# A two-layer hybrid decoder trunk: conditioning columns of layer 1 computed in another part of the kernel

**Trace summary.** How to read it: one execution, slowest core, us unless ns; L and a number is a source line. 1 busy time by engine, 2 the same in 40 slices (tenths; PEclk the granted TensorE clock), 3 DMA queues, 4 the chain that set the end, 5 groups by cost and what they waited for, 6 DMA issues and landing times.

```text
span 2501.4 us, 32892 instructions
## 1 busy us (share of the span) xinstructions
PE 2397.1 (96%) x13077; PEld 2075.4 (83%) x13077; DVE 1936.2 (77%) x2130; ACT 1158.6 (46%) x1504; POOL 174.0 (7%) x120
## 2 busy tenths in 40 slices
PE   2599999999999999999999999999999999999998
PEld 2599988888888888888879998888888888888886
DVE  7889897888898888889886578778789565655657
ACT  0264475545534434434436446655543443443442
POOL 0002100010011011011010120001001101101001
PEclk9999999999999999999999999999999999999999
DMA  9998477877898898998866536678788655656653
GB/s 387 392 339 297 144 268 240 306 278 265 291 339 312 290 346 304 317 315 313 298 202 177 155 118 194 227 260 286 252 285 303 187 191 191 190 187 193 186 193 118
DMA packets 205053, 633.78 MB, mean 253 GB/s; under 512 B 20236, under 2 KB 20964, under 8 KB 203620
## 3 DMA queue, kind: packets, MB, share of 16 engines
q1 hardware_dynamic: 200320, 614.80, 72.2%
q0 software_dynamic: 3008, 16.32, 1.7%
q10 hardware_dynamic: 1572, 0.56, 0.1%
HBM read 629.50 MB, written 2.10 MB: 252 GB/s over the span
## 4 chain that ended last, share of the span: by engine, by line
PE 90%; DVE 6%; issue 1%; DMA 1%; ACT 1%; SPq 0%; DVEq 0%; ACTq 0%
PE PS L1658 46%; PE PS L1684 17%; PE PS L1686 8%; PE PS L1626 8%; PE PS L1667 4%; PE PS L1640 2%; DVE ACC L1082 2%; DMA RAW<-in_w_ada 1%; DVE WL L1091 1%; PE PS L1715 1%; PE PS L1558 1%; PE PS L1591 1%; DVE CV L1298 0%; DVE ACC L985 0%; PE PS L1847 0%
## 5 line engine op out<-in xcount | busy, mean ns | idle before, releaser
L1091 DVE TENSOR_TENSOR WL<-RAW,WH 128x1024 fp32r<-128x1024 f32 (+1 forms) x800 | 993.8, 1248 | 446.4 <-ACT WH L686 445.4
L686 ACT ACTIVATE WH<-RAW 128x1024 fp32r<-128x1024 f32 (+1 forms) x800 | 831.8, 1044 | 1082.0 <-PE PS L1658 555.1
L1684 PE MATMUL PS<-HT,WH 128*128 128x512 f32 x1792 | 632.5, 398 | 0.0
L1686 PE MATMUL PS<-HT,WL 128*128 128x256 f32 x1792 | 502.5, 280 | 0.0
L1684 PEld LDWEIGHTS PS<-HT,WH 128*128 128x128 f32 x1792 | 336.5, 188 | 82.3 <-issue 0.5
L985 DVE SCALAR_TENSOR_TENSOR ACC<-ADR,CT,ACC 128x1024 f32<-128x1024 f32 x300 | 392.1, 1307 | 11.7 <-DMA ADR<-in_w_ada 9.8
L1658 PE MATMUL PS<-WH,T2h 128*128 128x512 f32 x1208 | 374.2, 391 | 0.0
L1658 PE MATMUL PS<-WL,T2h 128*128 128x512 f32 x1208 | 372.2, 389 | 0.0
L1658 PE MATMUL PS<-WH,T2l 128*128 128x512 f32 x1208 | 371.9, 389 | 0.0
L1686 PEld LDWEIGHTS PS<-HT,WL 128*128 128x128 f32 x1792 | 338.4, 189 | 0.7 <-issue 0.5
L1658 PE MATMUL PS<-WH,HT 128*128 128x512 f32 x1024 | 289.8, 396 | 0.0
(11 more groups left out here) (297 smaller groups left out, 2046.2 us busy)
## 6 DMA issues: line engine op xcount, KB each, us to landing
RAW<-in_w SPq DMA_DIRECT2D x512, 512.0 KB, 4.0
ADR<-in_w_ada SPq DMA_DIRECT2D x320, 512.0 KB, 5.5
RAW<-in_w_in SPq DMA_DIRECT2D x192, 512.0 KB, 3.8
RAW<-in_w_ada SPq DMA_DIRECT2D x64, 512.0 KB, 15.8
RAW<-in_w_out SPq DMA_DIRECT2D x64, 512.0 KB, 5.0
RAW<-in_w_in SPq DMA_DIRECT2D x32, 264.0 KB, 2.6
GB<-in_b_ada POOLq DMA_DIRECT2D x8, 512.0 KB, 7.6
LNG<-in_ln_g POOLq DMA_DIRECT2D x4, 1024.0 KB, 7.7
```

Of the source, the lines that this page charges most:

```text
L686: act.activation(WH[:, wh_slot(layer, n), 0:w], RAW[:, k, 0:w], ACT.Copy).then_inc(hi_done.sem, 1)
L1091: tt(WL[:, k, 0:w], RAW[:, k, 0:w], WH[:, wh_slot(layer, n), 0:w].bitcast(F32), ALU.subtract).then_inc(lo_done.sem, 1)
L1684: mm(bank(p, j)[:, :], WH[:, wh, cols], HT[:, kt, :, :], start=kt == 0, stop=False, skip_group_check=True)
L1686: ins = mm(bank(p, j)[:, SEQ:2 * SEQ], WL[:, wl, cols], HTh[:, kt, :], start=False, stop=kt == KT - 1, skip_group_check=True)
```

**Old kernel.**

- median time: 2500.45 us
- profiled execution, its own time: 2503.25 us
- its span: 2501.4 us
- TensorE matmul busy: 2397.1 us (96%)
- VectorE busy: 1936.2 us (77%)
- ScalarE busy: 1158.6 us (46%)
- GpSimd busy: 174.0 us (7%)
- chain that ended last, TensorE / VectorE: 90% / 6%
- granted TensorE clock, mean: 0.994

**Reference program.**

```python
cond = jax.nn.silu(c)
for l in range(DEPTH):                                   # DEPTH = 2, x is 256 x 2048
    ada = (cond @ w_ada[l] + b_ada[l])[:, None, :]       # w_ada[l]: 2048 x 12288 f32
    sh_m, sc_m, g_m, sh_f, sc_f, g_f = jnp.split(ada, 6, axis=-1)
    h = x * (1.0 + sc_m) + sh_m
    y = hybrid_mixer(h, ...)     # h @ w_in (2048 x 6672), three head groups, @ w_out
    x = layer_norm(ALPHA * x + (1.0 + g_m) * y, ln_g[l, 0], ln_b[l, 0])
    h = x * (1.0 + sc_f) + sh_f
    y = jnp.square(jax.nn.relu(h @ w1[l])) @ w2[l]       # D_FF = 8192
    x = layer_norm(ALPHA * x + (1.0 + g_f) * y, ln_g[l, 1], ln_b[l, 1])
```

**Patch.** Groups 18 to 21 (layer 1's feed-forward shift and scale) are computed in the mixer of layer 1, at the same units as groups 6 to 9 are in layer 0. Group 16 now runs over units 93 to 106. Groups 12 to 15 are spread over more units of layer 0's feed-forward part, which ends its conditioning at unit 364. `turned` is built over both layers: groups 18 and 19 stay in it, 20 and 21 (due at 50 and 92) leave it.

```diff
 ADA_PLAN = [[(6, 0, 18), (7, 19, 34), (8, 35, 50), (9, 75, 92), (4, 93, 106), (5, 107, 134),
-             (10, 144, 172), (11, 173, 195), (12, 196, 220), (13, 221, 248), (14, 249, 266),
-             (15, 267, 292), (18, 293, 315), (19, 316, 340), (20, 341, 364), (21, 365, 392)],
-            [(16, 80, 106), (17, 107, 134), (22, 144, 172), (23, 173, 195)]]
+             (10, 144, 172), (11, 173, 195), (12, 196, 248), (13, 249, 292), (14, 293, 340),
+             (15, 341, 364)],
+            [(18, 0, 18), (19, 19, 34), (20, 35, 50), (21, 75, 92), (16, 93, 106), (17, 107, 134), (22, 144, 172),
+             (23, 173, 195)]]
...
-        turned = [q for q, _, due in sorted(ADA_PLAN[0], key=lambda x: x[2]) if q % 12 // 2 not in (2, 5)
-                  and due not in (50, 92)]
+        turned = [q for plan in ADA_PLAN for q, _, due in plan if q % 12 // 2 not in (2, 5) and due not in (50, 92)]
```

**Estimate beforehand.** The prediction took TensorE to bound the kernel wherever the change acts and summed 2500.45 - 3.1 + 1.5 + 6.1 + 2 to about 2507 us, 8 in 10 between 2500 and 2514; slower by over 0.2% had chance 0.63.

**Outcome.** Change in run time: +0.44%.

The changed kernel takes 2511.68 us (median of five runs, 2506.39 to 2512.63), the kernel before 2500.33 us beside it. The ratio is 1.0044, 95% interval 1.0033 to 1.0055: slower by 11.3 us. The traced executions were 2512.40 us for the changed kernel and 2503.25 us for the kernel before, which is 2.9 us above that kernel's median; so the two traces differ by 9.2 us and not by 11.3.

A forecast was written before the change was run, and what follows sets the result against it.

The forecast's parts named there:

- Time freed in the feed-forward part: Layer 0's feed-forward part: TensorE busy throughout, so thinning VectorE and DMA frees nothing; four fewer transposed groups save 3.1 us.
- Price of the transposed sums in the mixer: Layer 1's mixer: two of the four moved groups come back as transposed sums on TensorE, plus 1.5 us.
- Price of the column sums: Layer 1's mixer: two groups summed by single-column matmuls, 16 weight loads of 192 ns each, 3.1 us per group, plus 6.1 us.
- the way to the other side: Layer 1's mixer: column sums fill TensorE's gaps at half cost, no wait gained; 2502 us, no change (within 0.2%: chance 0.33).
- It fits: Layer 1's mixer: VectorE can take 64 more passes, 82 us, since layer 0 runs this load at 88.46 us of 100.
- 2 us for new waits: Layer 1's mixer: may gain layer 0's waits of TensorE on VectorE (1.5, 1.0, 0.9 us); 2 us added.

**Why the prediction was right in direction and too small.**

**The main cause.** The change puts 64 VectorE passes of 1.28 us into layer 1's mixer, where VectorE has little room, and TensorE then waits for VectorE. With those passes cut to 8 of 1024 columns, and loads and TensorE work left as they were, the kernel took 2499.61 us against 2511.68 us for the changed kernel and 2501.45 us for the kernel before: the whole loss was gone. In the changed kernel's trace TensorE loses 13.0 us to the kernel before in that mixer, and they can be booked as

- 5.9 us of new waits of TensorE for VectorE (2.5, 1.0, 1.5 and 0.9 us), less 1.3 us by which an older wait shrank,
- 3.4 us for two falls of the granted clock to its lower level behind the waits of 2.5 and 1.5 us (0.79 over 8 us and 0.72 over 6 us, 1.7 us each),
- 5.0 us for the four sums on TensorE.

This adds up to 13.0 us. Layer 0 gives 3.2 us back. The first two parts, 8.0 us, are those that went with the thin passes; that run fell by 12.1 us, and of the rest 2.8 us are a lower clock that its trace has for less time elsewhere, and 1.3 us stay unassigned. The third part is read off the timeline and not shown by a run: with the column sums cut to one of eight the kernel took 2512.48 us, no less, and in its trace TensorE waited 1.4 us longer for VectorE.

**Time freed in the feed-forward part is worth nothing but TensorE's share: right.** The prediction said that TensorE is busy throughout layer 0's feed-forward part with much or little on VectorE. VectorE's work from 1000 to 1100 us fell from 86.46 to 72.83 us and TensorE stayed at 100. What was gained is four transposed sums: 3.2 us measured, 3.1 predicted.

**Price of the transposed sums in the mixer, 1.5 us for two: right.** In the timeline of the changed kernel a sum by eight transposes takes 0.79 us until the next matmul starts.

**Price of the column sums, 6.1 us for two: too large.** For a sum by single-column matmuls it multiplied 16 weight loads by their 192 ns. The changed kernel's timeline shows that instructions overlap:

```profile
1411.32 1.04 PE L1568 MATMUL PS<-K,ACC 128*128 128x128 f32 x8
1412.11 0.48 PE L1667 MATMUL PS<-HT,WH 128*128 128x256 f32 x2
...
1468.83 1.84 PE L1551 MATMUL PS<-K,ACC 128*128 128x1 f32 x16
1470.54 0.48 PE L1667 MATMUL PS<-HT,WH 128*128 128x256 f32 x2
```

From the first instruction of a sum to the next matmul it is 0.79 us transposed and 1.71 us by columns, so two column sums take 3.4 us, not 6.1. Of that, group 20's at unit 50 cost nothing net: the delay from unit 41 to 68 grew by 0.02 us, since TensorE had waited for VectorE around there before anyway. The prediction named this as the way to the other side, together with no new wait; the first half came true for one of the two groups, the second did not.

**"It fits", with 2 us for new waits: the step that failed.** It compared busy shares over 100 us: layer 0 ran the same conditioning at 88.46 us of 100 on VectorE with TensorE at 98.15. Those were the microseconds 200 to 300, behind layer 0's first pass. For the like stretch of layer 1, 1400 to 1500 us, it was right: VectorE 88.22 us, TensorE 99.03 us. But layer 1's first pass also scales the residual, eight instructions or 9.8 us that layer 0 lacks, and there VectorE came to 96.03 us, from 1300 to 1400 us. The changed kernel's timeline of VectorE shows what a late VectorE does:

```profile
1354.34 1.22 DVE L1243 TENSOR_TENSOR X<-X,LNB 128x1024 f32<-128x1024 f32 x1
1355.48 1.28 DVE L985 SCALAR_TENSOR_TENSOR ACC<-ADR,CT,ACC 128x1024 f32<-128x1024 f32 x1
1356.67 1.22 DVE L1091 TENSOR_TENSOR WL<-RAW,WH 128x1024 fp32r<-128x1024 f32 x1
1357.81 1.28 DVE L985 SCALAR_TENSOR_TENSOR ACC<-ADR,CT,ACC 128x1024 f32<-128x1024 f32 x1
1359.01 3.49 DVE L1091 TENSOR_TENSOR WL<-RAW,WH 128x1024 fp32r<-128x1024 f32 x3
...
1366.49 1.22 DVE L1091 TENSOR_TENSOR WL<-RAW,WH 128x1024 fp32r<-128x1024 f32 x1
1367.63 1.22 DVE L1010 TENSOR_REDUCE TOTAL<-PS 128x8 f32<-128x1024 f32 x1
1368.88 0.17 DVE L1013 TENSOR_TENSOR ADA<-TOTAL,PT 128x8 f32<-128x8 f32 x1
```

No row has idle time before it. The last one, in program order behind all the others, writes the conditioning columns (ADA) that TensorE needs before it may go on with the unit that comes three after the sum. TensorE had issued that sum at 1360.11 us and had stopped when the result came (next view). With the residual scaling cut to 8 of 512 columns that wait and the fall of the clock behind it were gone, and the kernel took 2507.10 us against 2511.68, so 4.6 us of the loss came from this one meeting of group 18 with the residual scaling. With groups 18 and 19 computed in layer 0's feed-forward part again it took 2505.59 us, 6.1 us less. The wait of 1.5 us, at 1580 us, shows the same picture: from 1540 to 1580 us VectorE has 38.81 us of work instead of 30.77, and a pass of group 21 stands right before the instruction that TensorE waits for.

**The clock was left out of the sum.** The changed kernel's timeline of TensorE at that place:

```profile
1366.02 0.61 PE L1658 MATMUL PS<-WH,HT 128*128 128x512 f32 x2
1369.10 1.03 PE L1658 MATMUL PS<-WH,HT 128*128 128x512 f32 x2 [2.47 <-DVE ADA L1013]
1369.93 1.05 PE L1658 MATMUL PS<-WL,HT 128*128 128x512 f32 x2
...
1374.01 0.62 PE L1658 MATMUL PS<-WL,HT 128*128 128x512 f32 x2
```

After 2.47 us of idle time a pair of matmuls takes 1.03 to 1.05 us instead of 0.61, and by 1374.01 us it is 0.62 again. So the wait costs 2.5 us and then 1.7 us more (a mean granted clock of 0.79 over the 8 us from 1366 us). The Trainium skill, page "TensorE: Matmul & The Clock Gate", Part 1, says that a gate sets the clock to 1.2 or 2.4 GHz by how busy TensorE has been. The trace agrees at this place: the granted clock is 1.00 from 1360 to 1369 us, 0.57 from 1369 to 1373 us, right behind the idle time, and 1.00 from 1373 to 1382 us. The prediction put the waits that it carried over from layer 0 at 2 us in all. Layer 0's mixer has falls of the clock as well, 0.91 over 20 us from 375 to 395 us in the kernel before (shown below), right behind the same wait of 1.5 us, and they belonged in the sum.

**The errors partly cancelled.** The sum had 2.7 us too much for column sums, 2.6 us too little for waits (5.9 - 1.3 instead of 2) and nothing for the clock's 3.4 us, so it was 3.3 us short. That the forecast of 2507 us came as near as 4.7 us to the measured 2511.7 is in part luck. It forecast a growth of 6.5 us; with the 3.3 us it would be 9.8 us. The span of the trace grew by 9.2 us, since the changed kernel was 0.75 us ahead before any changed group. The median grew by 11.3 us; the rest lies in the kernel before, whose traced execution, 2503.25 us, was 2.9 us slower than its median.

**Open.** How often each fall of the clock comes is not known; the traces show one execution each. The mean granted clock of single executions differed, 0.990 to 0.993 in five of the changed kernel (its fastest, 2506.39 us, had 0.993), so the booking above holds for the traced one. That the wait of 0.9 us comes from the added passes is shown only by its going with them.

**What to carry to other kernels.**

A helper engine's busy share over 100 us does not say whether more work fits: compare like stretches, look at the passes in which its work already peaks, and at what the main engine needs from the end of its queue there. The price of a wait of the main engine includes the slower clock that may come behind it: here it mostly did behind waits of 1.5 us and more. Durations of overlapping weight loads are not to be added; take the time from the first instruction of a group to the next matmul.

**What the runs showed of the hardware.**

In the changed kernel's trace single waits of TensorE of 2.5, 2.0 and 1.5 us in the mixers were each followed at once by half the clock, which cost 1.7 us beyond the wait. Behind the waits of 1.0 and 0.9 us the clock stayed.

A fall does not come at each execution of the same instructions. The kernel before had a mean granted clock of 0.91 from 375 to 395 us, in layer 0's mixer:

```profile
375.00:395.00 20.00, 18.53 (x95) 14.99 (x95) 13.91 (x14) 8.92 (x18) 0.00 (x0) 0.91 0.66 212
```

The kernel with one column sum of eight, whose work and whose wait of 1.5 us are the same up to there, had 1.00 there:

```profile
375.00:395.00 20.00, 18.82 (x108) 15.72 (x108) 14.19 (x14) 12.59 (x25) 0.00 (x0) 1.00 0.65 205
```

Nor does it need idle time of TensorE. With the residual scaling made thin in layer 1, the clock fell in layer 0 with TensorE busy throughout, behind a column sum among small matmuls; in the kernel before the same stretch had full clock. First that kernel, then the kernel before:

```profile
413.00:419.00 6.00, 6.00 (x33) 5.38 (x33) 5.37 (x7) 0.99 (x2) 0.00 (x0) 0.72 0.48 148
```

```profile
413.00:419.00 6.00, 6.00 (x43) 5.48 (x43) 5.25 (x6) 1.41 (x3) 0.00 (x0) 1.00 0.46 150
```

The kernel with one column sum of eight was 4.6 us ahead of the kernel before at unit 128 of layer 0, ahead of all that was changed in it. So one trace against one trace is uncertain by some microseconds, and the steps between marks say more than the spans.
